# State-space reorderings by selection matmuls instead of small transfers, and q, k scaled on VectorE

**Profiler page.** The page is one execution under the profiler, slowest core; times in us unless marked ns, Lnnn a source line. Parts: engine busy times, 40 slices in busy tenths (PEclk is TensorE's granted clock), DMA queues, the critical chain, the costliest instruction groups (busy, mean ns, idle before and its releaser), DMA issues.

```text
span 652.5 us, 9874 instructions
## 1 busy us (share of the span) xinstructions
PE 596.3 (91%) x3431; PEld 507.8 (78%) x3431; DVE 510.6 (78%) x752; ACT 439.3 (67%) x695; POOL 39.5 (6%) x64
## 2 busy tenths in 40 slices
PE   2999898999399899995899999999999999999797
PEld 2987787899399799874888887888778877888575
DVE  4997955765687765668399989999899989999752
ACT  6569986776387763453477779677877778777541
POOL 6013211000011000001000000000000000000000
PEclk9899997999599999997899999999999999999889
DMA  9997241424224346541089999999999999999101
GB/s 237 316 284 274 82 130 65 129 88 135 71 86 142 124 165 236 176 171 65 0 284 354 360 380 324 320 346 383 352 312 352 362 378 320 315 363 360 55 0 65
DMA packets 60148, 146.17 MB, mean 224 GB/s; under 512 B 14897, under 2 KB 15250, under 8 KB 60114
## 3 DMA queue, kind: packets, MB, share of 16 engines
q1 hardware_dynamic: 59770, 145.54, 64.6%
q0 software_dynamic: 288, 0.17, 0.4%
q10 hardware_dynamic: 56, 0.01, 0.0%
HBM read 143.60 MB, written 1.05 MB: 222 GB/s over the span
## 4 chain that ended last, share of the span: by engine, by line
PE 72%; ACT 12%; DVE 8%; issue 4%; SPq 2%; DMA 1%; ACTq 0%; DVEq 0%
PE pj L1421 16%; PE pj L1423 16%; PE pj L1422 16%; PE sc L1421 4%; PE sc L1423 4%; PE sc L1422 4%; ACT whi L553 3%; ACT qn L679 2%; DVE wlo L884 2%; PE pj L1739 2%; ACT pst L665 2%; SPq L442 1%; PE ov L1562 1%; PE tp L1785 1%; DVE al L911 1%
## 5 line engine op out<-in xcount | busy, mean ns | idle before, releaser
L884 DVE TENSOR_TENSOR wlo<-raw,whi 128x2048 fp32r<-128x2048 f32 x134 | 304.9, 2287 | 30.5 <-ACT whi L553 30.4
L553 ACT ACTIVATE whi<-raw 128x2048 fp32r<-128x2048 f32 x134 | 256.5, 1917 | 44.2 <-PE pj L1423 23.9
L1421 PE MATMUL pj<-whi,hgh 128*128 128x512 f32 x256 | 103.6, 405 | 0.0
L1423 PE MATMUL pj<-whi,hgl 128*128 128x512 f32 x256 | 101.2, 395 | 0.0
L1422 PE MATMUL pj<-wlo,hgh 128*128 128x512 f32 x256 | 100.9, 394 | 0.0
L1421 PE MATMUL pj<-whi,ah 128*128 128x512 f32 x160 | 65.1, 407 | 3.1 <-ACT qn L679 2.9
L1423 PE MATMUL pj<-whi,al 128*128 128x512 f32 x160 | 63.4, 396 | 0.0
L1422 PE MATMUL pj<-wlo,ah 128*128 128x512 f32 x160 | 63.3, 396 | 0.0
L1423 PEld LDWEIGHTS pj<-whi,hgl 128*128 128x128 f32 x256 | 48.2, 188 | 11.3
L1421 PEld LDWEIGHTS pj<-whi,hgh 128*128 128x128 f32 x256 | 48.5, 190 | 10.3 <-DVE hgl L923 0.5
L1422 PEld LDWEIGHTS pj<-wlo,hgh 128*128 128x128 f32 x256 | 48.3, 189 | 10.0
(11 more groups left out here) (305 smaller groups left out, 1043.4 us busy)
## 6 DMA issues: line engine op xcount, KB each, us to landing
raw<-in_w_exp_gate_dram SPq DMA_DIRECT2D x64, 512.0 KB, 4.6
raw<-in_w_exp_up_dram SPq DMA_DIRECT2D x64, 512.0 KB, 6.1
raw<-in_w_exp_down_dram SPq DMA_DIRECT2D x64, 512.0 KB, 5.5
raw<-in_w_in_dram SPq DMA_DIRECT2D x44, 512.0 KB, 5.3
raw<-in_w_attn_up_dram SPq DMA_DIRECT2D x8, 512.0 KB, 4.4
raw<-in_w_out_dram SPq DMA_DIRECT2D x8, 512.0 KB, 4.7
raw<-in_w_ple_gate_dram SPq DMA_DIRECT2D x8, 512.0 KB, 6.3
raw<-in_w_ssm_up_dram SPq DMA_DIRECT2D x4, 512.0 KB, 4.5
```

The lines of the kernel that those rows point to most:

```text
L553: e.activation(whi[:, i % NSPL, :], raw[:, i % NRAW, :], ACT.Copy).then_inc(hi_done, 1)
L884: w.tensor_tensor(wlo[:, i % NRAW, :], raw[:, i % NRAW, :], whi[:, i % NSPL, :].bitcast(F32), ALU.subtract).then_inc(lo_done, 1)
L1421: m.matmul(o, lh, rh, start=start, stop=False, skip_group_check=True)
L1423: return m.matmul(o, ll, rh, start=False, stop=stop, skip_group_check=True)
```

**Starting point.**

- time, median of 3 runs: 653.79 us (652.61 to 655.38)
- the profiled execution's own time: 654.35 us
- its span in the trace: 652.5 us
- TensorE busy: 596.3 us (91%)
- VectorE busy: 510.6 us (78%)
- ScalarE busy: 439.3 us (67%)
- GpSimd busy: 39.5 us (6%)
- data moved: 146.17 MB, mean 224 GB/s
- mean granted TensorE clock: 0.963

**Reference program.**

```python
h = rms_norm(x, attn_norm_g[i])
proj = h @ w_in[i]                                  # 1024 -> 3 * 1024 + 512 + 2048
q, k, v, u, g = jnp.split(proj, split_points, axis=-1)
q = rms_norm(q.reshape(bsz, s, 8, 2, 64), q_norm_g[i])
k = rms_norm(k.reshape(bsz, s, 8, 2, 64), k_norm_g[i])
...
o = diff_attention(q, k, v, lam)                    # 8 heads, two softmaxes of each
...
y_s = s5_ssm(u, ...)                                # scan of 32 groups x 64 complex states, then Re(C s) + D u
z = jax.nn.gelu(y_s)
z = z * jax.nn.sigmoid(z @ w_glu[i] + b_glu[i])
y_ssm = z @ w_ssm_up[i]
```

**Change tried.**

- The 16 transfers that make u4 and the 32 that make y are gone. TensorE multiplies slices of the identity matrix, 32 columns wide, with uT or with the outputs; the results land in PSUM at other partitions. ScalarE copies u4 out of it; VectorE reads y from it while it adds the D u term.
- Every state-space group stands two half-pieces earlier (BT_AT, BU_AT, Y_AT), so that there is a group every two pieces, and all four output steps are inside the q, k, v stage; the last one used to stand behind head 0's piece.
- q and k are scaled by one VectorE instruction over all 1024 elements of a partition, not by sixteen ScalarE instructions of 64.
- GELU's argument is formed at the end of head 1's turn on VectorE and its product at the end of head 2's, not in the middle of head 2's.
- The spread of lambda over the partitions moves to another PSUM bank and two half-pieces later.

(The declarations of the semaphores are left out.)

```diff
@@ -70,9 +70,9 @@
 NQ = ST // 4
-BT_AT = {7: 0, 13: 1, 17: 2, 21: 3}
-BU_AT = {9: 0, 15: 1, 19: 2, 23: 3}
-Y_AT = {13: 0, 17: 1, 21: 2}
+BT_AT = {5: 0, 11: 1, 15: 2, 19: 3}
+BU_AT = {7: 0, 13: 1, 17: 2, 21: 3}
+Y_AT = {11: 0, 15: 1, 19: 2, 23: 3}
 QN_AT = {4 * i + 4: i for i in range(4)}
@@ -426,21 +426,6 @@
                         sp.dma_start(cst[:, i], a[nm][0].rearrange("(k g) h s -> (g h) k s", g=8)).then_inc(bc_in, 16)
-                if n == 9:
-                    sp.wait_ge(pj_read[G_U % 2], read_count(G_U))
-                    for i in range(CH):
-                        for jj in range(4):
-                            sp.dma_start(u4[32 * i:32 * i + 32, :, jj, :], uT[32 * jj:32 * jj + 32, :, i, :])\
-                                .then_inc(u4_in, 16)
-                if n in (19, 23):
-                    q = (n - 19) // 4
-                    sp.wait_ge(ysb_done, q + 1)
-                    for i in range(CH):
-                        for jj in range(4):
-                            sp.dma_start(y[32 * jj:32 * jj + 32, 2 * q:2 * q + 2, NCH * i:NCH * i + NCH],
-                                         ysb[q][32 * i:32 * i + 32, :, jj, :]).then_inc(y_in, 16)
@@ -600,6 +585,12 @@
+            def u4_evac():
+                act.wait_ge(u4_pe, 1)
+                e.activation(u4[:].rearrange("p k j m -> p (k j m)"), sc[:].rearrange("p r n -> p (r n)"), ACT.Copy)\
+                    .then_inc(u4_done, 1)
             def decay_rows(k):
@@ -669,17 +660,6 @@
-            def qk_norm(i):
-                act.wait_ge(qk_rs, i + 1)
-                if i:
-                    act.wait_ge(qt_pe, 2 * i)
-                src, dst = pj[:, (G_Q + i) % 2, :], qn[:].rearrange("p t n -> p (t n)")
-                for q in range(16):
-                    ins = e.activation(dst[:, DH * q:DH * q + DH], src[:, DH * q:DH * q + DH], ACT.Copy,
-                                       scale=nrm[:, 16 + q:17 + q])
-                ins.then_inc(pj_read[(G_Q + i) % 2], 1)
             def qt_evac(i, half):
@@ -691,9 +671,6 @@
                 full(act, G)
-                if i:
-                    act.wait_ge(y_in, 16 * 16)
                 e.activation(v[:, :, 512 * i:512 * i + 512], pj[:, G % 2, :].rearrange("p (t n) -> p t n", t=2),
@@ -713,24 +690,20 @@
                     c_evac()
-                if n == P_QKV + 2:
-                    decay_rows(0)
+                    u4_evac()
+                if n in (6, 9, 11, 13):
+                    t_evac((6, 9, 11, 13).index(n))
+                if n in (4, 7, 9, 11):
+                    ex_expand((4, 7, 9, 11).index(n))
                 if n in (5, 8, 10, 12):
-                    ex_expand((5, 8, 10, 12).index(n))
-                if n in (6, 9, 11, 13):
-                    k = (6, 9, 11, 13).index(n)
+                    k = (5, 8, 10, 12).index(n)
                     bt_evac(k)
                     cz_expand(k)
-                if n in (8, 11, 13):
-                    decay_rows((8, 11, 13).index(n) + 1)
-                if n in (7, 10, 12):
-                    t_evac((7, 10, 12).index(n))
-                if n == 11:
-                    ysb_evac(0)
+                    if n == 10:
+                        ysb_evac(0)
+                    decay_rows(k)
                 i = (n - P_QKV) // 2
                 if n % 2 == 1:
-                    if 1 <= i <= 4:
-                        qk_norm(i - 1)
                     qk_squares(i) if i < 4 else v_evac(i - 4)
@@ -745,8 +718,6 @@
                 if j == 0:
-                    t_evac(NQ - 1)
-                if j == 1:
                     ysb_evac(1)
@@ -1054,8 +1025,6 @@
             split_lo(4)
-            dve.wait_ge(lam_pe, 1)
-            w.tensor_copy(lam[:], sc[:, 1, 0:1]).then_inc(lam_done, 1)
             weighted_c(0)
@@ -1072,12 +1041,24 @@
                 st.do(tt_(new[:, 1], new[:, 1], t1[:, 1], ALU.add))
-            for i in range(5):
-                table(i)
-            split_lo(6)
-            table(5)
-            split_lo(7)
+            def qk_norm(i):
+                dve.wait_ge(qk_rs, i + 1)
+                if i:
+                    dve.wait_ge(qt_pe, 2 * i)
+                tt_(qn[:].rearrange("p t (q d) -> p (t q) d", d=DH),
+                    pj[:, (G_Q + i) % 2, :].rearrange("p (q d) -> p q d", d=DH),
+                    nrm[:, 16:32].unsqueeze(2).to_broadcast([P, 16, DH]), ALU.mult).then_inc(pj_read[(G_Q + i) % 2], 1)
+            def y_evac(q):
+                dve.wait_ge(yt_pe, q + 1)
+                for k in (2 * q, 2 * q + 1):
+                    ins = w.scalar_tensor_tensor(
+                        out=y[:, k, :], in0=uT[:, k].rearrange("p i m -> p (i m)"), scalar=col[:, C_D + k:C_D + k + 1],
+                        in1=ov[:, S * (k % 2):S * (k % 2) + S], op0=ALU.mult, op1=ALU.add)
+                ins.then_inc(y_read, 1)
             def rotate(k):
@@ -1108,35 +1089,42 @@
                 tt_reader[:] = [(rot_done, k + 1)]
+            for i in range(5):
+                table(i)
+            split_lo(6)
+            qk_norm(0)
+            dve.wait_ge(lam_pe, 1)
+            w.tensor_copy(lam[:], tp[:, 0:1]).then_inc(lam_done, 1)
+            table(5)
+            split_lo(7)
+            weighted_b(1)
             rotate(0)
             split_lo(8)
-            weighted_b(1)
+            qk_norm(1)
             weighted_c(1)
             split_lo(9)
+            weighted_b(2)
+            qk_norm(2)
+            rotate(1)
             split_lo(10)
-            weighted_b(2)
+            weighted_c(2)
             split_lo(11)
-            rotate(1)
-            weighted_c(2)
+            weighted_b(3)
+            qk_norm(3)
+            rotate(2)
+            y_evac(0)
             split_lo(12)
-            weighted_b(3)
+            weighted_c(3)
             split_lo(13)
-            rotate(2)
-            weighted_c(3)
-            split_lo(14)
-            split_lo(15)
             rotate(3)
-            split_lo(16)
+            for i in range(14, 17):
+                split_lo(i)
...
             def gelu_argument():
-                dve.wait_ge(y_in, 16 * 32)
-                for k in range(NQ):
-                    st.add(w.scalar_tensor_tensor(
-                        out=y[:, k, :], in0=uT[:, k].rearrange("p i m -> p (i m)"), scalar=col[:, C_D + k:C_D + k + 1],
-                        in1=y[:, k, :], op0=ALU.mult, op1=ALU.add))
-                st.wait()
+                dve.wait_ge(y_read, 2)
+                tt_free()
                 st.do(tt_(tf, yf, yf, ALU.mult))
@@ -1149,11 +1137,12 @@
                     dve.wait_ge(oh_done, j - 2)
+                    dve.wait_ge(z_done, 1)
                     w.scalar_tensor_tensor(out=ol[:, j - 3, :], in0=tp[:, 0:S], scalar=subg[:, 0:1],
                         .then_inc(ol_done, 1)
-                if j == 2:
-                    gelu_argument()
+                if j == 1:
+                    y_evac(1)
                 if j == HEADS:
@@ -1171,8 +1160,6 @@
                     split_lo(P_G + j + AHEAD)
-                if j == 2:
-                    gelu_product()
                 if j in (3, HEADS):
@@ -1203,6 +1190,10 @@
                     ins.then_inc(o_done, 1)
+                if j == 1:
+                    gelu_argument()
+                if j == 2:
+                    gelu_product()
@@ -1507,14 +1498,38 @@
                 pe.wait_ge(lam_sum, 1)
+                pe.wait_ge(ptl_done, 1)
+                m.matmul(tp[:, 0:1], ones[0:1, :], lams[0:1, 0:1], start=True, stop=True).then_inc(lam_pe, 1)
+            def inputs_by_chunk():
+                pe.wait_ge(pj_read[G_U % 2], read_count(G_U))
                 pe.wait_ge(pj_read[1], 1)
-                m.matmul(sc[:, 1, 0:1], ones[0:1, :], lams[0:1, 0:1], start=True, stop=True).then_inc(lam_pe, 1)
+                for b in range(2):
+                    for jj in range(4):
+                        for i in range(CH):
+                            q = slice(32 * jj, 32 * jj + 32)
+                            o = sc[32 * i:32 * i + 32, b, :].rearrange("p (k j m) -> p k j m", k=2, j=4)[:, :, jj, :]
+                            ins = m.matmul(o, ident[:, q], uT[:, 2 * b:2 * b + 2, i, :], start=True, stop=True,
+                                           skip_group_check=True)
+                ins.then_inc(u4_pe, 1)
+            def outputs_by_channel(pair):
+                pe.wait_ge(ysb_done, pair + 1)
+                for i in range(CH):
+                    for jj in range(4):
+                        q = slice(32 * i, 32 * i + 32)
+                        o = ov[32 * jj:32 * jj + 32, :].rearrange("p (k i m) -> p k i m", k=2, i=CH)[:, :, i, :]
+                        ins = m.matmul(o, ident[:, q], ysb[pair][:, :, jj, :], start=True, stop=True,
+                                       skip_group_check=True)
+                ins.then_inc(yt_pe, 1)
...
                 if k == 0:
-                    pe.wait_ge(lam_done, 1)
```

(19 more changed lines are left out.)

**After the run.** New time over old: 0.986, so faster.

| | before | changed |
|---|---|---|
| time, median of 5 runs each | 653.79 us (652.61 to 655.38) | 644.51 us (644.17 to 647.91) |
| ratio, 95% interval | | 0.986 (0.9845 to 0.9876) |
| the profiled execution's own time, its span | 654.35, 652.5 us | 647.91, 645.9 us |

The change is faster by 9.3 us. The changed kernel's profiled execution happens to be the longest of its five (the others took 644.17 to 644.88 us), so the two traces show 6.6 us between them, not 9.3.

What follows compares the result with a forecast made beforehand. TensorE was taken to bound this stretch; 11.8 + 2 + 2.5 + 1 - 6 - 1 = 10 us gained, from 653.8 to 643.5 us, with 635 to 650.5 us holding it 8 times in 10.

Steps and rivals of the forecast that it cites:

- The main cause, the long wait in the head loop: Head loop: TensorE's 11.8 us wait for the copy of wT, behind y's sixteen transfers in a row; nearly all counted as gained.
- The clock behind the gap: Stretch from 170 us, granted clock 0.57, work resumed from 174.5 us: about 2 us more comes back.
- The selection matmuls: Added to TensorE: 64 matmuls of 128 columns, 32 channels wide, about 6 us in all, all on the path.
- the price per column: Selection matmuls: 0.73 ns a column, from the kernels' 32 matmuls of 80 columns on average in 1.86 us.
- The relief of ScalarE in the q, k, v stage: q, k, v stage: ScalarE gives up about 13 us of scalings, VectorE takes 5 us; 2.5 us gained on the path.
- 1 us of clock: At 100 to 120 us: the granted clock of 0.83 may rise, another 1 us gained.
- New waits of about 1 us from the tighter order and GELU: State-space steps in tighter order, and VectorE crowded with 3 us of GELU behind head 0: about 1 us lost.

**Why the prediction was right, and which steps were off.**

- **The forecast of the time** was 643.5 us, 10.3 us faster; measured were 644.51 us and 9.3 us. That it came so close is in part luck: the selection matmuls were put 2.1 us too dear, and the q, k, v stage together with the new waits 3.5 us too favourable.
- **The main cause, the long wait in the head loop: held, but the reason given for it was only half of it.** In the kernel before, TensorE waited 11.8 us at once for ScalarE's copy of head 1's transposed weights, which stood behind GELU's sigmoid, which stood behind y. In the changed kernel all waits for that copy are 1.8 us instead of 12.8 us. What makes the difference is that y's second half is ready early, not how it is moved. With the transfers kept and only issued one load earlier in the kernel before, the time was 646.59 us, ratio 0.9864, against 0.986 for the whole change. With only y's matmuls put into the kernel before, it was 647.1 us (0.9887). With y's transfers put back into the changed kernel, where the second sixteen start at 141.5 us, it was 643.9 us (0.9818). The prediction gave the cause as sixteen transfers in a row, which take about 10 us to issue. The other part was where they stood: SyncE issued them from 155.97 us, though ScalarE's copy of their source ended at 149.9 us, because it sat in the load of a weight piece whose slot wasn't free.
- **The clock behind the gap, 2 us: held.** Before, TensorE resumed at 174.5 us at a granted clock of 0.50, which lasted until 178.4 us; half of these 3.9 us is lost. Around the gap (145 to 180 us) the mean granted clock went from 0.80 to 1.00. The traces agree: from head 1 to head 5 they show 10.7 us gained, the waits there account for 8.9 us (11.0 less for the weights' copy, 2.1 more for ol, the low part of a head's output), and 1.8 us are left.
- **The selection matmuls, 6 us: mis-sized, they took 3.9 us** (1.88 for u4 and 1.01 us for y's second half; the first half is taken to cost the same, as its records start from 110.5 to 111.4 us and the second's from 150.6 to 151.4 us). The step that failed was the price per column. The trace has two records, or passes, for each of these matmuls. 64 passes of 128 columns took 1.88 us, and the kernel products' 64 passes of 80 columns on average took 1.86 us: both 29 ns a pass.
- **The relief of ScalarE in the q, k, v stage, 2.5 us and 1 us of clock: failed.** The wait for ScalarE's scaling went (2.9 us), and so did 1.9 us for another copy of ScalarE before the state-space outputs. But waits of 3.6 us for VectorE came before these outputs, so that, with two small ones, the stage waits only 1.1 us less. The mean granted clock from 60 to 145 us is 0.96 in both traces, so the 1 us of clock didn't come. The scaling on VectorE stood before a rotation (the state-space step that TensorE's output products need), and it waits for TensorE's transposes to have read its buffer (VectorE idle for 9.94 us). With two rotations, and the first reading of y with them, put before the scalings and nothing else changed, the kernel took 639.95 us, ratio 0.9775. That is 0.86% under the change as made, about 5.6 us (from the two ratios). With the scaling back on ScalarE it took 642.39 us (0.9817).
- **New waits of about 1 us from the tighter order and GELU: too low.** Beside the 3.6 us above, 2.1 us more for ol came. GELU's product (1.14 us on VectorE at 172.9 us in the chain) now stands right before the first part of ol (at 174.1 us) that TensorE waits for; that this makes the 2.1 us is read from the chain and wasn't tried alone.
- The balance in us, forecast and read from the traces: the gap 11.8 and 11.0; the clock behind it 2 and 1.8; the q, k, v stage 3.5 and 1.1; the matmuls -6 and -3.9; new waits -1 and, for ol, -2.1. They add to 10.3 and 7.9; with about 0.9 us lost at the start of the changed kernel's profiled execution, 7.0 us, near the 6.6 us between the spans. The timed difference of 9.3 us is larger since that execution took 3.4 us more than its kernel's median (the kernel before's 0.6 us more). Why it was longer is open, but for the 0.9 us at its start.

**What to carry to other kernels.**

When an engine waits long for data that a transfer brings, look first at what the issuing engine was doing when the source became ready: here it sat in a load whose slot wasn't free, and issuing the transfers one load earlier, ahead of it, gave 1.4%. Order each engine's program by when inputs come free, not by what frees another engine: a 1.2 us instruction that waits for a buffer holds back all that stands behind it. Before replacing transfers with matmuls, check that something waits for them; where the transfers start early enough, no cost of theirs showed here (0.9818 with them, 0.986 with the matmuls).

**What the runs showed of the hardware.**

Narrow matmuls (32 columns of weights) whose outputs go in turn to four groups of 32 partitions had a price per pass and not per column in the two cases here: 64 passes of 128 columns in 1.88 us, 64 passes of 80 columns on average in 1.86 us, 29 ns each. Every pass has its own load of weights, and these come at the same spacing (16 in 0.46 us), so whether the passes or the loads set the price isn't shown. The projections' matmuls of 256 columns follow each other every 0.12 us, which by the column would be about 58 ns for 128 columns, twice as much. The Trainium skill's page TensorE: Matmul & The Clock Gate (Part 3, Measured speedup vs the span model) has column packing of three tiles (32 columns of weights, 512 streamed columns) at 2.38 times; the estimated 2.0 times for four groups at 128 columns seen here agree in kind. The Trainium skill's page TensorEngine Tiling (Array Packing), section Instruction Overhead, gives each matmul an overhead of about 60 cycles, so that one column takes as long as sixty; at 2.4 GHz that is an estimated 25 ns. The 29 ns a pass are near that.

The small transfers between on-chip buffers took 0.60 us each to issue on SyncE, 0.64 us from one to the next, and a median of 2.3 us to land (1.8 to 4.4 us over the 32 for y in the kernel before). Sixteen took 10.2 to 11.1 us of SyncE's time, and landing came once at the end (1.83 us in the chain). The Trainium skill's page DMA: Bandwidth & Descriptors (Anatomy of one DMA) gives a fixed cost of about 2.0 us for a transfer that GpSimd issues; the landings of these, which SyncE issued, are of the same size.
